# Prompt attention: a unit's value products moved ahead of the next unit's transposes on TensorE

## What was changed

In iteration n the values of unit n-1 are issued before, instead of after, the transposes of unit n. Nothing else differs.

```diff
@@ -1177,9 +1177,9 @@
                         scores(n + 1)
                     if old_early(n + 2):
                         old_scores(n + 2)
-                    turn(n, groups[n])
                     if n:
                         values(n - 1)
+                    turn(n, groups[n])
                     if n + 1 == len(units):
                         values(n)
                     for f in fins[n]:
```

## The computation

```python
def nsa_attend_block(q, gates, qpos, kc, vc, ks_blk, vs_blk, kw, vw, wpos):
    ...
    p_c = masked_softmax(jnp.einsum('bqghd,bngd->bghqn', qg, kc) * scale, mask_c)
    o_c = jnp.einsum('bghqn,bngd->bqghd', p_c.astype(vc.dtype), vc)
    ...
    p_s = masked_softmax(jnp.einsum('bqghd,bgqkd->bghqk', qg, kg) * scale, mask_s)
    o_s = jnp.einsum('bghqk,bgqkd->bqghd', p_s.astype(vg.dtype), vg)
    ...
    mask_w = (dist >= 0) & (dist < WINDOW) & (wpos >= 0)[None, :]
    p_w = masked_softmax(jnp.einsum('bqghd,blgd->bghql', qg, kw) * scale, mask_w)
    o_w = jnp.einsum('bghql,blgd->bqghd', p_w.astype(vw.dtype), vw)
    ...
    o = g[:, :, 0] * o_c + g[:, :, 1] * o_s + g[:, :, 2] * o_w
```

## The kernel as it stood

| | |
|---|---|
| median of 3 runs | 1776.35 us (1775.44 to 1780.03) |
| profiled execution | 1784.09 us, its span 1782.4 us |
| TensorE matmul busy over the span | 1639.4 us (92%) |
| VectorE, ScalarE, GpSimd busy | 763.7, 581.9, 361.0 us |
| prompt attention | from about 346 to 636 us of the span |
| transposes of `p_att` in it | 512, busy 75.1 us |
| products with `kv_rows` in it | 1056, busy 72.8 us |

### Profiler output for the unedited kernel

The page is one execution under the profiler, slowest core; times in us unless marked ns, Lnnn a source line. Parts: engine busy times, 40 slices in busy tenths (PEclk is TensorE's granted clock), DMA queues, the critical chain, the costliest instruction groups (busy, mean ns, idle before and its releaser), DMA issues. The chain is left out here.

```text
span 1782.4 us, 26674 instructions
## 1 busy us (share of the span) xinstructions
PE 1639.4 (92%) x11237; PEld 1253.2 (70%) x11237; DVE 763.7 (43%) x1278; ACT 581.9 (33%) x1111; POOL 361.0 (20%) x236
## 2 busy tenths in 40 slices
PE   4999898899999989999999958998999999998698
PEld 4445566566666679999987747885999975554485
DVE  3221111256666676650098844333321444445443
ACT  4102111255555452222245533334431412222221
POOL 1111000011100022322189734110220200000231
PEclk9999998889999999999999979999999999999799
DMA  9222163222111001111110164113000130002621
GB/s 327 95 82 48 62 172 89 83 96 96 49 49 49 2 17 48 48 37 47 28 37 25 36 174 173 60 51 89 25 25 24 37 106 1 24 24 95 227 95 65
DMA packets 119676, 129.88 MB, mean 73 GB/s; under 512 B 16728, under 2 KB 91914, under 8 KB 119430
## 3 DMA queue, kind: packets, MB, share of 16 engines
q1 hardware_dynamic: 118950, 127.56, 22.8%
q0 software_dynamic: 608, 0.63, 0.3%
HBM read 107.05 MB, written 23.18 MB: 73 GB/s over the span
## 5 line engine op out<-in xcount | busy, mean ns | idle before, releaser
L154 PE MATMUL banks<-h_T_rest,w_ssd_high 128*128 128x352 f32 x480 | 156.0, 325 | 0.0
L154 PE MATMUL banks<-h_T_high,w_ssd_high 128*128 128x352 f32 x480 | 155.8, 325 | 0.0
L154 PE MATMUL banks<-h_T_high,w_ssd_rest 128*128 128x352 f32 x480 | 155.2, 323 | 0.0
L154 PE MATMUL banks<-w_attn,h_T 128*128 128x408 f32 (+5 forms) x432 | 148.2, 542 | 2.7 <-DMA w_attn<-in_w_in_even_dram 2.7
L154 PEld LDWEIGHTS banks<-w_attn,h_T 128*128 128x128 f32 (+1 forms) x432 | 74.4, 182 | 74.8 <-issue 52.8
L154 PE MATMUL banks<-w_r,h_T 128*128 128x512 f32 (+1 forms) x320 | 116.4, 550 | 0.0
L1283 DVE TENSOR_REDUCE neg_max_att<-banks 128x1 f32<-128x512 f32 (+7 forms) x128 | 84.5, 669 | 48.3 <-PE banks L154 47.7
L154 PE MATMUL banks<-out_even_w_high,mix_high 128*128 128x512 f32 (+1 forms) x216 | 87.3, 404 | 13.5 <-DVE out_even_w_rest L2214 13.5
L1202 ACT ACTIVATE p_att<-banks,neg_max_att 128x512 f32<-128x512 f32 (+7 forms) x128 | 86.6, 678 | 26.5 <-DVE neg_max_att L1283 24.7
L154 PEld LDWEIGHTS banks<-h_T_high,w_ssd_rest 128*128 128x128 f32 x480 | 90.9, 189 | 0.0
L154 PEld LDWEIGHTS banks<-h_T_high,w_ssd_high 128*128 128x128 f32 x480 | 90.2, 188 | 0.6 <-issue 0.6
(11 more groups left out here) (487 smaller groups left out, 3467.7 us busy)
## 6 DMA issues: line engine op xcount, KB each, us to landing
w_mod_late<-in_w_mod_dram SPq DMA_DIRECT2D x8, 2048.0 KB, 7.9
w_ssd<-in_w_in_even_dram SPq DMA_DIRECT2D x20, 512.0 KB, 3.9
w_mod_rows<-in_w_mod_dram SPq DMA_DIRECT2D x4, 2048.0 KB, 20.3
xin<-in_x_prompt_dram SPq DMA_DIRECT2D x8, 512.0 KB, 10.9
cmp_w<-in_nsa_cmp_w_dram SPq DMA_DIRECT2D x8, 512.0 KB, 7.8
silu_z_T<-in_state_ssd_dram SPq DMA_DIRECT2D x8, 512.0 KB, 4.2
out_dram<-silu_z_T SPq DMA_DIRECT2D x8, 512.0 KB, 3.5
out_even_x_rows<-in_x_prompt_dram SPq DMA_DIRECT2D x8, 512.0 KB, 3.6
```

Of the source, the lines that this page charges most:

```text
L154: return nc.tensor.matmul(out, lhsT, rhs, start=start, stop=stop, skip_group_check=True)
```

## Expected

It took the roughly 3.5 us loop through ScalarE, as long as TensorE's work, to bound the prompt attention. Costs of 22, 9, 2 and 4 us, less 4, gave about +33 us: 1808 us, range 1788 to 1826.

## Measured

The changed kernel takes 1826.12 us (1825.92 to 1826.96) where the kernel before took 1776.35 us: 49.8 us slower by the medians. The predicted 1808 us had the direction; the time lies at the upper edge of the range, which ended at 1826 us.

The account below looks back on a forecast made before the run.

Parts of the forecast that it names:

- At most 16 us can be gained by filling TensorE's idle time: Prompt attention: TensorE is busy 273.7 of 290.0 us, so reordering to fill its idle time gives back at most 16 us.
- Values ahead of the turning cost their own length: Most units from block 4: values put first delay turn, copy, exponentials and next scores by 1.31 to 1.75 us.
- the prediction's terms for them (0.5 and three times 1.1): Blocks 4 to 7: four compressed units cost some 2 us together, causal units 1.1 to 1.7 us each.
- The 0.25 us of overlap: End of the delay by values put first: some 0.25 us of pipelining, taken off their length of 1.31 or 1.75 us.
- The loop through ScalarE: Joined unit: turning, copy of unit n, then exponentials of unit n+1; about 3.5 us, as long as TensorE's own work.
- The values of a branch's first unit come closer to the scaling of their bank: First unit of each branch: values come closer to the scaling that frees their bank, an estimated 4 us slower.
- Blocks 0 to 3 are neutral: Query blocks 0 to 3: the order is only rotated around the loop, so no change in time.
- The third and fourth window units of blocks 4 to 7 give back about 4 us: Third and fourth joined units: values put first do cover a wait there, giving back about 4 us.
- the sum of 33 us: Whole kernel: all the prediction's costs less what is given back, together about +33 us; slower was given 0.91.
- the prediction's terms for them (22, 9 and 2 us, less 4): From block 4: 16 causal units about 22 us, 8 joined about 9, four compressed some 2; 4 us given back.

## Looking back

### Why the prediction was right in direction and short in size

**The main cause: the delayed turning.** The change cost 49.8 us because, from query block 4 on, the value products now hold up work that other engines wait for; blocks 4 to 7 hold 36.8 of the 43.9 us by which the prompt attention grew in the profile. In seven of the nine iterations of such a block TensorE waits for the exponentials of unit n before it issues either the values or the turning. ScalarE and VectorE take the copies of unit n's turned blocks ahead of, or between, the maxima and exponentials of unit n+1. Values put before the turning therefore hold up copies and exponentials, by their own length where there is no slack, and TensorE waits that length again at the next scores: in one iteration of block 5 the values hold back the turning by 1.46 us, and the iteration grows from 5.47 to 6.93 us. With the values first in 16 such iterations alone (those whose values don't open a branch) the kernel took 1800.23 us against 1778.33 us of the kernel before; with the exponentials and maxima of these iterations also put ahead of the copies it took 1782.43 us, against 1778.32 us of the kernel before and 1787.07 us for that order alone. So the price of 21.9 us hangs on the copies' place in ScalarE's and VectorE's order: without it 4.1 us are left, which the noise covers. Part of the price comes through the clock, which was lower once the new waits were there: in the profiled execution 7.4 us of it are longer busy time of TensorE for the same work, and with the waits gone again blocks 4 to 7 ran at a granted clock of 1.00.

The Trainium skill, "TensorE: Matmul & The Clock Gate", section "Architectural detail: the array is 16× 32×32, not 1× 128×128", states that ScalarE and VectorE work their queues strictly in order. The trace agrees: in that iteration of block 5 a row maximum was ready at 534.68, and ScalarE stood idle until a copy could start at 535.76 and took the exponential of that maximum after it, at 536.24.

**The second cause, the bank of the values.** The value products of all branches (compressed, causal, window) use one PSUM bank, and those that open a branch wait until the last branch has been scaled out of it. The turning used to cover that. With the values first only in the 23 iterations that open a branch the kernel took 1812.67 us against 1778.33 us. In blocks 0 to 3, where 11 of them lie and TensorE has no early wait for exponentials, the blocks grew by 13.7 us, with 9.9 us of waits for the scaling and 5.1 us for exponentials that came late behind them. Blocks 4 to 7, where the other 12 have the early wait as well, grew by 18.9 us, but with only 0.8 us of waits for the scaling; the waits for exponentials grew by 11.2 us and TensorE's busy time by 7.0 us, so there it is the main cause again. No kernel gave the values a second bank; that the bank is the cause in blocks 0 to 3 rests on these waits, and on the plain iterations of the same blocks, where values first brought no such growth.

Point by point:

- *At most 16 us can be gained by filling TensorE's idle time, and little of it will be.* Right, and even that gain did not come: with the values first only in the 32 iterations that neither open a branch nor have the early wait the kernel took 1776.96 us against 1778.33 us, ratio 0.9994 (0.9975 to 1.0013).
- *Values ahead of the turning cost their own length in most units from block 4 on, some 1.1 to 1.7 us each, the compressed ones 0.5.* The mechanism was right. The size was right at full clock: block 4, at a granted clock of 1.00, grew by 3.8 us for four such iterations, and the prediction's terms for them (0.5 and three times 1.1) give 3.8. The 21.9 us for all 16, 1.4 us each, look like the forecast price but are in part luck: by its terms these 16 are about 18 us, and the growth in the profile holds 7.4 us of busy time at a lower clock that it did not have. The 0.25 us of overlap that it took off were 0.07 in the iteration of block 5 (values of 1.53 us held the turning back by 1.46).
- *The loop through ScalarE has hardly slack, since TensorE already waits for an exponential at 531.64, at a joined unit's next scores.* The conclusion held, the reading did not: the wait there is 0.17 us, as long as the gap that the same trace gives as "issue" before the values at 530.40. The wait that shows the tight loop comes 1.06 us later, at the next turning, whose weight load stood 0.76 us for an exponential (532.70).
- *The values of a branch's first unit come closer to the scaling of their bank, an estimated 4 us.* The mechanism was right, but this is the term of the sum that was mis-sized: it has 4 us, and the openers of blocks 0 to 3 alone cost 13.7. In the changed kernel TensorE's waits for the scaling rose from 0.4 to 19.1 us in the stage, 16.0 us of them in blocks 0 to 3. The sum would have held this had it followed the chain of one opener, here in block 2 after the change: coefficient transposes at 395.98, ScalarE's copy of them only at 397.68 behind an exponential, the scaling at 398.35, the values at 399.10.
- *Blocks 0 to 3 are neutral, since the order is only rotated around the loop.* Wrong for the iterations that open a branch: blocks 1 to 3 grew by 11.2 us, and by 13.1 us with only these iterations changed. Nearly right for the others: with only these changed, blocks 1 to 3 grew by 1.4 us. Block 0 got shorter by 4.1 us through a clock that rose sooner, which no term had.
- *The third and fourth window units of blocks 4 to 7 give back about 4 us.* Not seen: with the values first there and in the plain iterations of blocks 0 to 3, blocks 4 to 7 grew by 0.6, 0.5, 0.5 and 1.3 us, 2.9 us in place of a gain of 4.
- *Not in the sum at all: TensorE's clock.* Some of the new waits were followed by a stretch at half clock (one is shown in the last section). In blocks 4 to 7 TensorE's busy time for the same work rose from 168.7 to 180.0 us; of these 11.3 us, 0.4 came in block 5, whose granted clock was 1.00, and 10.9 in blocks 4, 6 and 7, at 0.92 to 0.94 (before: 1.00, 1.00 and 0.97). How much of it lengthened the stage is open, since part of that time would else have been waiting. It is the second reason why the sum of 33 us fell short: if all of it did, blocks 4 to 7 grew by 25.5 us for other reasons, where the prediction's terms for them (22, 9 and 2 us, less 4) give 29. That the time came as near as the upper edge of the range is then in part luck, since these terms were a little too large and made up for some of what was missing.

### What to carry to other kernels

When two pieces of work on the busiest engine can be swapped, ask which of them other engines are waiting for: the one whose output feeds the loop goes first, even where both seem to be equally ready. Then look at what stands in the same queue of those engines; a copy ahead of an exponential made the length of a 1.5 us product part of the loop here, and putting the exponentials ahead took it out again. Waits on the busiest engine can cost more than their own length: here its clock fell after some of them. A fixed resource such as one PSUM bank shared by successive branches has to be followed link by link at the moment of its handover, also in stages that are otherwise saturated.

### What the runs showed of the hardware

In the changed kernel TensorE's clock fell after some of the new waits and not after others. Windows view of it in block 4 (stretch and its length, busy us and instructions of TensorE, its weight loads, VectorE, ScalarE and GpSimd, then TensorE's granted clock, the DMA share and GB/s):

```profile
485.00:487.00 2.00, 0.04 (x2) 0.04 (x2) 0.99 (x2) 1.65 (x5) 0.00 (x0) 0.97 1.05 399
487.00:490.00 3.00, 2.47 (x8) 1.31 (x10) 0.42 (x1) 0.00 (x0) 0.00 (x0) 0.50 0.30 112
490.00:493.00 3.00, 3.00 (x26) 2.34 (x22) 1.46 (x3) 0.00 (x0) 0.00 (x0) 0.50 0.00 0
```

TensorE had stood for 2.21 us before 486.96, and then ran at 0.50, the 1.2 GHz level, until after 493; the 20 value products took 2.40 us in place of 1.31. In block 6 it fell to 0.50 shortly after a wait of 1.41 us (574.63), while in block 5 waits of 2.02 and 2.23 us left it at 1.00; so the length of the wait alone does not tell. In block 0 the changed kernel's clock was up by 353, while that of the kernel before stayed at 0.50 for most of the block, which is why block 0 alone came out 4.1 us shorter. The kernel with the values first in the 32 plain iterations rose sooner there too (0.76 over the block), and the five kernels with the old order in the plain iterations, the kernel before among them, did not (0.53 to 0.55). Each is one trace, so that the order moves the rise is a guess.

The Trainium skill, "TensorE: Matmul & The Clock Gate", section "What's actually happening", says that the throttled state is the default and that activity releases it. The rows agree in direction: the clock fell to 0.50 after a wait and came back while the products ran.
